# Attention with a quarter of the softmax row sums made by TensorE in 128x32 column tiles, and key/value generation's second half issued earlier

## The chip, the cores and the metric

The kernel runs on the eight NeuronCores of one Trainium2 chip, the same program on every core, each with its own share of the queries. The metric is the device time of the slowest core in microseconds. The cores exchange nothing during the kernel, so one core's trace tells how the time comes about.

## The reference

One encoder layer: a gated MLP mixer and a latent attention mixer in parallel, an output projection, and a convolutional gated MLP. The change lies in attention alone:

```python
D_MODEL, BATCH, SEQ, N_HEADS = 1024, 2, 8192, 8
Q_RANK, KV_RANK, QK_NOPE, QK_ROPE, V_DIM = 384, 256, 128, 64, 128

def mla_branch(c_q, c_kv, k_rope, positions, ...):
    q = rms_norm((rms_norm(c_q) @ w_uq) per head)          # 192 wide, last 64 rotated
    kv = (rms_norm(c_kv) @ w_ukv).reshape(B, S, N_HEADS, QK_NOPE + V_DIM)
    k = rms_norm(concat(kv[..., :128], k_rope))            # 192 wide, last 64 rotated
    def attend(q_blk):
        s = einsum('bqhd,bkhd->bhqk', q_blk, k) * scale
        p = softmax(s, axis=-1)
        return einsum('bhqk,bkhd->bqhd', p, v)
```

A core computes 2048 queries (and two at the borders, apart) against all 8192 keys of its sequence, for eight heads. Softmax needs, for each query, the sum of the exponentials over all keys.

## The kernel before, in words

Attention goes through 16 half heads `b` (head `h = b // 2`, 1024 queries each), and in each through 64 key blocks `kt` of 128 keys; `n = 64 * b + kt` numbers all 1024 blocks. Keys lie on the partitions of a score tile, queries along its 1024 columns, which take two PSUM banks. For each block:

- TensorE makes `scores(n)` with six matmuls over 64 rows each (L689 to L694): the lower and the upper 64 rows of the array work side by side, each for its own bank.
- ScalarE takes the exponential of the tile (L959) into one of six buffers `Pb` (`NP = 6`) in SBUF, bf16.
- TensorE multiplies it with the values, `values_1` (L709, L710) and `values_2` (L718, L719), two 64-row matmuls each, summed in banks 4 and 5 over the half head.
- VectorE adds two buffers at once, 2048 columns wide, into the float32 tile `accS` (`add_pair`). At the end of a half head `fold` adds its two halves to `accF`, TensorE's `sums` (L754, L755) multiply that with a float32 matrix of ones, which adds over the partitions, ScalarE's `inverse` makes the reciprocal by a logarithm and an exponential, and VectorE's `normalise` multiplies the output with it. `take_a` (ScalarE) and `take_b` (VectorE, L1440) copy the output out of banks 4 and 5.

Keys and values aren't kept for all heads. They are generated from the latent `kvnT` in groups `g` of 512 keys, 16 a head, by `make_1` (L727, L733) and `make_2` (L746, L749), ten matmuls each; ScalarE's `k_out` copies the keys out, VectorE's `v_out` the values (L1416), and SyncE sends two DMAs behind each. `GEN_AT` says at which `n` a group is made: every four blocks in the first half head, and from `n % 128 = 72` on every six or eight blocks for the next head, so that odd half heads have groups at kt 8, 14, ... 56 and even ones from the third on at kt 0, 6, ... 48. The last half head has none. `SUM_AT` puts the sums of a half head at kt 6 of the next.

All engines run programs in an order written out by hand, and semaphores tie them together. PSUM banks 0-1, 2-3 and 6-7 are a ring of three slots, used in turn by scores, generation and sums: the list `USER` has the users in TensorE's order, and `slot_free` makes a user wait until the one three places ahead of it has been read. TensorE's loop takes two blocks a step:

```python
for n in range(0, N_ALL, 2):
    make_1 (if n in GEN_AT); sums (if n in SUM_AT)
    scores(n + 3); values_1(n - 2); values_1(n - 1)
    make_2 (if n in GEN_AT)
    scores(n + 4); values_2(n - 2); values_2(n - 1)
```

ScalarE's exponential of block n waits for the scores, and for the values matmuls and the addition of block n - 6, whose buffer it overwrites.

Of the kernel before, what the change touches and what calls it, by code (L numbers as in the profile page):

```python
# [8 lines left out]
BF16 = mybir.dt.bfloat16  # L9
# [11 lines left out]
H = 8  # L21
# [58 lines left out]
_c = 0  # L80
# [11 lines left out]
def build():  # L92
# [38 lines left out]
    def sem(name):  # L131
        return es.enter_context(nc.semaphore(name))
# [70 lines left out]

    KT = mem.alloc(S, BF16, "B")
# [82 lines left out]
    a_tk, a_skn, a_red, a_nrm, a_rk = [sem("a_" + n) for n in ("tk", "skn", "red", "nrm", "rk")]  # L287
# [6 lines left out]
    p_oca, p_fold = sem("p_oca"), sem("p_fold")  # L294
# [35 lines left out]
    SUM_AT = {64 * b + 70: b for b in range(2 * H - 1)}  # L330
    TURN, USER = {}, []
# [6 lines left out]
    for _n in range(0, N_ALL, 2):  # L338
        _new = []
        if _n in GEN_AT:  # L340
            _new.append(("g", 16 * GEN_AT[_n][0] + GEN_AT[_n][1]))
        if _n in SUM_AT:
            _new.append(("b", SUM_AT[_n]))
        for _x in (_n + 3, _n + 4):
            if _x < N_ALL:
                _new.append(("s", _x))
        for _u in _new:
            TURN[_u] = len(USER)
            USER.append(_u)
# [130 lines left out]
    def pe_prog(e):  # L480
# [182 lines left out]
        def slot_free(kind, i):  # L663

            u = TURN[(kind, i)]
            if u >= 3:
                was, j = USER[u - 3]
                if was == "s":
                    e.wait_ge(p_exp, j + 1)
                elif was == "g":  # L670
                    e.wait_ge(k_ev, j + 1)
                    e.wait_ge(w_ev, j + 1)
                else:
                    e.wait_ge(p_ln, j + 1)
# [81 lines left out]

        for g in range(4):
            make_1(0, g)
            make_2(0, g)
# [3 lines left out]
        for n in range(0, N_ALL, 2):  # L763
            if n in GEN_AT:
                make_1(*GEN_AT[n])
            if n in SUM_AT:
                slot_free("b", SUM_AT[n])
                sums(SUM_AT[n], *ring("b", SUM_AT[n]))
            if n + 3 < N_ALL:
                scores(n + 3)  # L770
            if n > 0:
                values_1(n - 2)
                values_1(n - 1)
            if n in GEN_AT:
                make_2(*GEN_AT[n])
            if n + 4 < N_ALL:
                scores(n + 4)
            if n > 0:
                values_2(n - 2)
                values_2(n - 1)  # L780
# [176 lines left out]
    def act_prog(e):  # L957
# [106 lines left out]
        act(rstdk, rstdk, AF.Ln, scale=1.0 / 192.0, bias=epsc).then_inc(a_rk, 1)  # L1064
        e.wait_ge(a_rk, 1)
# [52 lines left out]
        for n in range(N_ALL):  # L1118
# [5 lines left out]
            if n >= NP:  # L1124
                e.wait_ge(p_pv, n - NP + 1)
                e.wait_ge(p_v2a, n - NP + 1)
                e.wait_ge(p_acc, (n - NP) // 2 + 1)
# [82 lines left out]
    def dve_prog(e):  # L1210
# [180 lines left out]
        e.memset(qrh[64:128, :], 0.0)  # L1391
        e.tensor_copy(out=qabs, in_=PB[0][:, 0:32]).then_inc(e_qab, 1)
# [25 lines left out]
        def add_pair(n):  # L1418
            b, kt = divmod(n, 64)
            i = n % NP  # L1420
            e.wait_ge(p_exp, n + 2)
            if kt == 0:
                if b > 0:
                    e.wait_ge(p_fold, b)
                e.tensor_copy(out=accS, in_=Pall[:, i * 1024:(i + 2) * 1024]).then_inc(p_acc, 1)
            else:
                e.wait_ge(p_acc, n // 2)
                tt(accS, Pall[:, i * 1024:(i + 2) * 1024], accS, ALU.add).then_inc(p_acc, 1)

        def fold(b):  # L1430
            e.wait_ge(p_acc, 32 * (b + 1))
# [19 lines left out]
        for n in range(0, N_ALL, 2):  # L1451
            b, kt = divmod(n, 64)
            if n in GEN_AT:
                v_out(*GEN_AT[n])
# [3 lines left out]
            add_pair(n)  # L1458
# [449 lines left out]
```

## Time and profile before

| | |
|---|---|
| median of three runs | 2862.02 us (2859.27 to 3147.2) |
| the profiled execution, its own time | 2863.1 us |
| its span on the slowest core (core 2) | 2861.6 us |
| spans of the eight cores | 2841.6 to 2861.6 us |
| busy: TensorE, VectorE, ScalarE, GpSimd | 2525.0, 2023.9, 1650.3, 484.5 us |
| granted TensorE clock, mean | 0.964 |

A span is the time from the first to the last instruction; the execution's own time lies 1.5 us over it. PE is TensorE's matmuls, PEld its weight loads, DVE VectorE, ACT ScalarE. An instruction's busy time is its record's length; a matmul's end is modelled, and its record overlaps the next one's. L959 and L1222 are helpers through which many operations go, so their shapes tell them apart.

### The profile page before, as it was taken

How to read it: one execution, taken by the hardware profiler on the slowest of the kernel's cores; microseconds unless marked ns; L12 is line 12 of the kernel's file. 1: busy time of each engine (PE TensorE's matmuls, PEld its weight loads, DVE VectorE, ACT ScalarE, POOL GpSimd, SP SyncE). 2: the span in 40 equal slices, each digit the busy share in tenths (PEclk: the TensorE clock that was granted, in tenths of full speed). 3: DMA queues.
4: the chain of work that ended last, by engine and by line, in shares of the span. 5: the costliest groups of instructions: out<-in, count | busy, mean ns of one | idle time of the engine just before them, and what ended most of it. 6: DMA issues, size and time to landing. Idle time of an engine off the chain costs nothing.

```text
span 2861.6 us, 58710 instructions; the slowest of 8 cores (2841.6 to 2861.6 us)
## 1 busy us (share of the span) xinstructions
PE 2525.0 (88%) x19562; PEld 1249.5 (44%) x19562; DVE 2023.9 (71%) x1789; ACT 1650.3 (58%) x1815; POOL 484.5 (17%) x431
## 2 busy tenths in 40 slices
PE   3876777999999999999999999798599989989989
PEld 1332235555454554545455454344244434444434
DVE  3766685999999999999999999745111157734871
ACT  2753573888888888888888888632011124412430
POOL 3632170000000000000000000024222223421440
PEclk9998897999999999999999999899799999999999
DMA  8853102000000000000000003110733234574645
GB/s 137 128 131 126 41 1 52 18 16 16 11 16 11 17 15 13 17 11 15 13 17 17 11 15 68 29 50 1 103 30 30 44 82 55 72 113 86 74 65 120
DMA packets 152138, 134.75 MB, mean 47 GB/s; under 512 B 42672, under 2 KB 131888, under 8 KB 151600
## 3 DMA queue, kind: packets, MB, share of 16 engines
q0 software_dynamic: 100480, 66.89, 18.3%
q1 hardware_dynamic: 51376, 64.11, 7.8%
q8 instruction: 176, 2.88, 0.4%
q14 instruction: 106, 0.87, 0.1%
HBM read 159.57 MB, written 13.11 MB: 60 GB/s over the span
## 4 chain that ended last, share of the span: by engine, by line
PE 44%; DVE 36%; issue 10%; DMA 5%; ACT 4%; POOL 1%; DVEq 1%; SPq 0%; ACTq 0%; POOLq 0%
DVE big L1222 27%; PE psum L319 25%; DVE big L1213 5%; PE psum L949 5%; ACT big L959 4%; DMA big<-wup 2%; PE psum L689 2%; PE psum L709 2%; PE psum L693 2%; PE psum L691 2%; PE psum L718 2%; DVE big L1306 1%; DMA big<-wC 1%; DVE big L1416 1%; DMA big<-posp 1%
## 5 line engine op out<-in xcount | busy, mean ns | idle before, releaser
L959 ACT ACTIVATE big<-psum,big 128x1024 bf16<-128x1024 f32 (+3 forms) x1143 | 1197.5, 1113 | 353.6 <-PE psum L319 281.9
L319 PE MATMUL psum<-big 128*128 128x512 bf16 (+3 forms) x5510 | 1049.1, 346 | 222.8 <-ACT big L959 47.9
L1222 DVE TENSOR_TENSOR big<-big 128x2048 f32<-128x2048 bf16 (+4 forms) x558 | 1195.6, 2145 | 65.7 <-ACT big L959 13.3
L319 PEld LDWEIGHTS psum<-big 128*128 128x128 bf16 x5510 | 464.5, 99 | 795.1 <-issue 316.6
L959 ACT ACTIVATE big<-psum 128x1024 bf16<-128x1024 f32 (+7 forms) x461 | 318.3, 713 | 587.6 <-PE psum L319 428.0
L689 PE MATMUL psum<-big 64*128 64x512 bf16 x1024 | 386.4, 377 | 38.9 <-DVE big L1416 25.6
L1222 DVE TENSOR_TENSOR big<-psum,big 128x512 f32<-128x512 f32 (+2 forms) x170 | 96.2, 600 | 416.0 <-ACT big L959 228.3
L690 PE MATMUL psum<-big 64*128 64x512 bf16 x1024 | 389.6, 380 | 0.0
L692 PE MATMUL psum<-big 64*128 64x512 bf16 x1024 | 386.4, 377 | 0.0
L694 PE MATMUL psum<-big 64*128 64x512 bf16 x1024 | 386.3, 377 | 0.0
L693 PE MATMUL psum<-big 64*128 64x512 bf16 x1024 | 385.8, 377 | 0.0
L691 PE MATMUL psum<-big 64*128 64x512 bf16 x1024 | 385.7, 377 | 0.0
L1213 DVE SCALAR_TENSOR_TENSOR big<-psum,big 128x1023 f32<-128x1023 f32 (+5 forms) x435 | 355.4, 842 | 34.9 <-ACT big L959 11.8
L1639 POOL TENSOR_TENSOR big<-big 128x512 bf16<-128x512 f32 (+7 forms) x227 | 257.5, 1151 | 545.3 <-DVE big L1222 246.6
L709 PE MATMUL psum<-big 64*128 64x512 bf16 x1024 | 304.9, 378 | 25.9 <-DVE big L1440 25.3
L718 PE MATMUL psum<-big 64*128 64x512 bf16 x1024 | 305.2, 378 | 0.7 <-PE psum L710 0.7
L710 PE MATMUL psum<-big 64*128 64x512 bf16 x1024 | 305.3, 378 | 0.0
L719 PE MATMUL psum<-big 64*128 64x512 bf16 x1024 | 305.3, 378 | 0.0
L1645 POOL DMA_DIRECT2D big<-wC x8 | 4.2, 562 | 1309.0 <-PE psum L749 1309.0
L959 ACT ACTIVATE big<-big 128x512 f32<-128x512 f32 (+6 forms) x182 | 146.0, 819 | 92.9 <-DVE big L1222 53.6
L689 PEld LDWEIGHTS psum<-big 64*128 64x128 bf16 x1024 | 96.1, 94 | 201.6 <-issue 147.6
L709 PEld LDWEIGHTS psum<-big 64*128 64x128 bf16 x1024 | 95.8, 94 | 133.5 <-issue 37.1
(97 smaller groups left out, 2262.2 us busy)
## 6 DMA issues: line engine op xcount, KB each, us to landing
big<-wup POOLq DMA_DIRECT2D x44, 512.0 KB, 6.3
big<-big SPq DMA_DIRECT2D x320, 64.0 KB, 2.0
big<-xkv POOLq DMA_DIRECT2D x12, 1024.0 KB, 18.7
big<-wdn POOLq DMA_DIRECT2D x16, 704.0 KB, 8.8
big<-xkv SPq DMA_DIRECT2D x4, 2048.0 KB, 9.5
big<-xq SPq DMA_DIRECT2D x4, 2048.0 KB, 17.9
out<-big SPq DMA_DIRECT2D x16, 512.0 KB, 8.0
xn_keep<-big SPq DMA_DIRECT2D x4, 1024.0 KB, 10.1
```

The lines of the kernel that those rows point to most:

```text
L319: inst = e.matmul(out, lhsT=l, rhs=rh, start=(i == 0), stop=(i == len(pairs) - 1))
L689: e.matmul(sa, lhsT=RT[LO, ks], rhs=QR[LO, h, qx], start=True, stop=False, skip_group_check=True)
L690: e.matmul(sb, lhsT=RT[HI, ks], rhs=QR[HI, h, qx], start=True, stop=False, skip_group_check=True)
L691: e.matmul(sa, lhsT=KT[LO, ks], rhs=QN[LO, h, qa], start=False, stop=False, skip_group_check=True)
L692: e.matmul(sb, lhsT=KT[HI, ks], rhs=QN[HI, h, qc], start=False, stop=False, skip_group_check=True)
L693: e.matmul(sa, lhsT=KX[LO, ks], rhs=QX[LO, h, qx], start=False, stop=True, skip_group_check=True).then_inc(p_sa, 1)
L694: e.matmul(sb, lhsT=KX[HI, ks], rhs=QX[HI, h, qx], start=False, stop=True, skip_group_check=True).then_inc(p_s, 1)
L709: e.matmul(PB[4], lhsT=VV[LO, ks], rhs=Pb[n % NP][LO, 0:512], start=first, stop=False, skip_group_check=True).then_inc(p_v1a, 1)
L718: e.matmul(PB[5], lhsT=VV[LO, ks], rhs=Pb[n % NP][LO, 512:1024], start=False, stop=end, skip_group_check=True).then_inc(p_v2a, 1)
L959: return e.activation(out=out, in_=in_, func=func, **kw)
L1213: return e.scalar_tensor_tensor(out=out, in0=in0, scalar=scalar, in1=in1, op0=op0, op1=op1)
L1222: return e.tensor_tensor(out=out, in0=in0, in1=in1, op=op)
```

## The change

Three things:

1. `make_2` is issued right after the first scores of its step, ahead of `values_1`.
2. In each half head the blocks 8-11, 22-25, 40-43 and 56-59 are left out of VectorE's pair additions (4 of every 16 blocks). For each such group of four, TensorE's new `columns` runs at the head of the step that begins four blocks after the group's first: eight matmuls of 512 columns with the weights `ones32`, a 128x32 matrix with ones in its first column and zeros elsewhere, each into its own 32 PSUM partitions, so that block i's sums over the keys stand in partition 32 i and zeros in the others. They take a slot of the ring. VectorE's `add_columns` adds the slot, 1024 columns, to the first half of `accS`. The exponential that overwrites a buffer of such a block waits for `p_col` where it waited for `p_acc`.
3. VectorE's order in a step: `fold` and `take_b` first, then `add_columns`, then `v_out`, then the pair addition. Before, `v_out` came first.

One semaphore (`a_rk`) is merged into another to make room for `p_col`.

```diff
+    ones32 = mem.alloc(32, BF16, "B")
...
+    COL = [64 * _b + _i for _b in range(2 * H) for _i in (8, 22, 40, 56)]
+    COL_AT = {_m + 4: _m for _m in COL}
+    COL_NO = {_m + _i: _c for _c, _m in enumerate(COL) for _i in range(4)}
+    ACC_NO, FOLD_AT = {}, []
+    for _n in range(0, N_ALL, 2):
+        if _n % 64 == 0 and _n > 0:
+            FOLD_AT.append(len(ACC_NO))
+        if _n in COL_AT:
+            ACC_NO[("c", COL_AT[_n])] = len(ACC_NO)
+        if _n not in COL_NO:
+            ACC_NO[_n] = len(ACC_NO)
+    FOLD_AT.append(len(ACC_NO))
...
+        if _n in COL_AT:
+            _new.append(("c", COL_AT[_n]))
...
+                elif was == "c":
+                    e.wait_ge(p_acc, ACC_NO[("c", j)] + 1)
...
+        def columns(m):
+            ba, bb = ring("c", m)
+            slot_free("c", m)
+            e.wait_ge(p_exp, m + 4)
+            for i in range(4):
+                qs = slice(32 * i, 32 * i + 32)
+                p = Pb[(m + i) % NP]
+                e.matmul(PB[ba][qs, :], lhsT=ones32, rhs=p[:, 0:512], start=True, stop=True)
+            for i in range(4):
+                qs = slice(32 * i, 32 * i + 32)
+                p = Pb[(m + i) % NP]
+                inst = e.matmul(PB[bb][qs, :], lhsT=ones32, rhs=p[:, 512:1024], start=True, stop=True)
+                inst.then_inc(p_col, 1)
+
...
         for n in range(0, N_ALL, 2):
+            if n in COL_AT:
+                columns(COL_AT[n])
             if n in GEN_AT:
                 make_1(*GEN_AT[n])
             if n in SUM_AT:
@@ -768,11 +801,11 @@
                 sums(SUM_AT[n], *ring("b", SUM_AT[n]))
             if n + 3 < N_ALL:
                 scores(n + 3)
+            if n in GEN_AT:
+                make_2(*GEN_AT[n])
             if n > 0:
                 values_1(n - 2)
                 values_1(n - 1)
-            if n in GEN_AT:
-                make_2(*GEN_AT[n])
...
             if n >= NP:
                 e.wait_ge(p_pv, n - NP + 1)
                 e.wait_ge(p_v2a, n - NP + 1)
-                e.wait_ge(p_acc, (n - NP) // 2 + 1)
+                if n - NP in COL_NO:
+                    e.wait_ge(p_col, 4 * COL_NO[n - NP] + 4)
+                else:
+                    e.wait_ge(p_acc, ACC_NO[(n - NP) // 2 * 2] + 1)
...
+        e.memset(ones32[:, 1:32], 0.0)
+        e.memset(ones32[:, 0:1], 1.0)
...
+        def add_columns(m):
+            ba, bb = ring("c", m)
+            e.wait_ge(p_col, 4 * COL_NO[m] + 4)
+            e.wait_ge(p_acc, ACC_NO[("c", m)])
+            tt(accS[:, 0:1024], psum[:, ba * 512:(ba + 2) * 512], accS[:, 0:1024], ALU.add).then_inc(p_acc, 1)
+
...
         for n in range(0, N_ALL, 2):
             b, kt = divmod(n, 64)
-            if n in GEN_AT:
-                v_out(*GEN_AT[n])
             if kt == 0 and b > 0:
                 fold(b - 1)
                 take_b(b - 1)
-            add_pair(n)
+            if n in COL_AT:
+                add_columns(COL_AT[n])
+            if n in GEN_AT:
+                v_out(*GEN_AT[n])
+            if n not in COL_NO:
+                add_pair(n)
             if n - 6 in SUM_AT:
                 normalise(SUM_AT[n - 6])
```

TensorE, a step without generation in the first half head: first before, where the last values of a step are followed by the scores of the next.

```order
L718 MATMUL psum<-big 128x512
L719 MATMUL psum<-big 128x512
L689 MATMUL psum<-big 128x512 [waits p_exp]
L690 MATMUL psum<-big 128x512
L691 MATMUL psum<-big 128x512
```

Now, at block 26 of that half head, where the group of blocks 22 to 25 is summed (L735 and L736 are `values_2`, L706 to L711 the scores, L781 and L785 `columns`):

```order
L735 MATMUL psum<-big 128x512
L736 MATMUL psum<-big 128x512
L781 MATMUL psum<-big 32x512 [waits p_exp]
L781 MATMUL psum<-big 32x512 x3
L785 MATMUL psum<-big 32x512 x4
L706 MATMUL psum<-big 128x512 [waits p_exp]
L707 MATMUL psum<-big 128x512
```

Eight matmuls, each with its weights, have come in between the values and the scores.

TensorE, the second half of a generation step, before (L693 and L694 end the first scores, L709 and L710 are `values_1`, L746 and L749 `make_2`):

```order
L693 MATMUL psum<-big 128x512
L694 MATMUL psum<-big 128x512
L709 MATMUL psum<-big 128x512 [waits p_exp,p_v2a,p_pv]
L710 MATMUL psum<-big 128x512
L709 MATMUL psum<-big 128x512 [waits p_exp]
L710 MATMUL psum<-big 128x512
L746 MATMUL psum<-big 128x128 [waits k_h1,w_h1]
L746 MATMUL psum<-big 128x128 x3
L749 MATMUL psum<-big 128x512
L746 MATMUL psum<-big 128x128 x4
L749 MATMUL psum<-big 128x512
L689 MATMUL psum<-big 128x512 [waits p_exp,k_ev,d_kx0]
```

And now (L763 and L766 are `make_2`, L726 and L727 `values_1`):

```order
L710 MATMUL psum<-big 128x512
L711 MATMUL psum<-big 128x512
L763 MATMUL psum<-big 128x128 [waits k_h1,w_h1]
L763 MATMUL psum<-big 128x128 x3
L766 MATMUL psum<-big 128x512
L763 MATMUL psum<-big 128x128 x4
L766 MATMUL psum<-big 128x512
L726 MATMUL psum<-big 128x512 [waits p_exp,p_v2a,p_pv]
L727 MATMUL psum<-big 128x512
L726 MATMUL psum<-big 128x512 [waits p_exp]
L727 MATMUL psum<-big 128x512
```

`make_2` has moved ahead of four values matmuls; the second scores of the step stand behind both, as before.

VectorE, from the end of an odd half head into the next head, before (128x2048 additions are `add_pair`, L1416 `v_out`, 128x1024 with p_sum `fold`, L1440 `take_b`, L1425 the first pair's copy, 128x1024 with p_inv `normalise`):

```order
L1416 CAST big<-psum 128x512 [waits w_mm]
L1222 TENSOR_TENSOR big<-big 128x1024 [waits p_acc,p_sum]
L1440 COPY big<-psum 128x512 [waits p_v2a,p_o]
L1425 CAST big<-big 128x2048 [waits p_exp,p_fold]
L1222 TENSOR_TENSOR big<-big 128x2048 [waits p_exp,p_acc] x2
L1416 CAST big<-psum 128x512 [waits w_mm]
L1222 TENSOR_TENSOR big<-big 128x2048 [waits p_exp,p_acc] x4
L1222 TENSOR_TENSOR big<-big 128x1024 [waits p_inv,p_oca,p_oc]
```

And now (L1454 is `v_out`, L1484 `take_b`, L1463 the first pair's copy, the addition with psum among its inputs `add_columns`):

```order
L1258 TENSOR_TENSOR big<-psum,big 128x1024 [waits p_col,p_acc]
L1258 TENSOR_TENSOR big<-big 128x2048 [waits p_exp,p_acc] x2
L1258 TENSOR_TENSOR big<-big 128x1024 [waits p_acc,p_sum]
L1484 COPY big<-psum 128x512 [waits p_v2a,p_o]
L1454 CAST big<-psum 128x512 [waits w_mm]
L1463 CAST big<-big 128x2048 [waits p_exp,p_fold]
L1258 TENSOR_TENSOR big<-big 128x2048 [waits p_exp,p_acc] x2
L1454 CAST big<-psum 128x512 [waits w_mm]
L1258 TENSOR_TENSOR big<-big 128x2048 [waits p_exp,p_acc]
L1258 TENSOR_TENSOR big<-psum,big 128x1024 [waits p_col,p_acc]
L1258 TENSOR_TENSOR big<-big 128x2048 [waits p_exp,p_acc]
L1258 TENSOR_TENSOR big<-big 128x1024 [waits p_inv,p_oca,p_oc]
```

The value copy of the group at kt 0 has gone behind `fold` and `take_b`, and two pair additions have given way to one of 1024 columns.

## Rows read from the trace of the kernel before

**Rows 1.** Stretches: start and end, us, busy us (count) by engine, clock, DMA share, GB/s.
```profile
475.00:1835.20 1360.20, 1288.61 (x12770) 684.65 (x12772) 1261.04 (x680) 1169.99 (x1194) 4.24 (x8) 0.99 0.08 17
```
**Rows 2.** Groups of instructions, attention: busy us, mean ns, idle before.
```profile
L1222 DVE TENSOR_TENSOR big<-big 128x2048 f32<-128x2048 bf16 x494 | 1131.2, 2290 | 45.5 <-ACT big L959 7.5
L959 ACT ACTIVATE big<-psum,big 128x1024 bf16<-128x1024 f32 x1024 | 1071.4, 1119 | 67.2 <-DVE big L1222 27.9 <-PE psum L694 15.7 <-PE psum L719 13.7
...
L1416 DVE CAST big<-psum 128x512 bf16<-128x512 f32 x125 | 85.8, 686 | 50.5 <-PE psum L746 50.5
...
L1222 DVE TENSOR_TENSOR big<-big 128x1024 f32<-128x1024 f32 x15 | 18.3, 1221 | 1.3 <-DVE big L1222 1.2
```
**Rows 3.** Order of time, last half head: start us, length us, instruction, count, idle before.
```profile
1794.75 35.83 DVE L1222 TENSOR_TENSOR big<-big 128x2048 f32<-128x2048 bf16 x15
...
1801.93 2.12 ACT L959 ACTIVATE big<-psum,big 128x1024 bf16<-128x1024 f32 x2 [0.28 <-DVE big L1222]
...
1800.79 0.37 PE L689 MATMUL psum<-big 64*128 64x512 bf16 x1
1800.80 0.39 PE L690 MATMUL psum<-big 64*128 64x512 bf16 x1
1801.01 0.37 PE L691 MATMUL psum<-big 64*128 64x512 bf16 x1
...
1801.87 0.38 PE L689 MATMUL psum<-big 64*128 64x512 bf16 x1
...
1803.18 0.37 PE L689 MATMUL psum<-big 64*128 64x512 bf16 x1
```
**Rows 4.** Order of time, TensorE: second half of a generation, then scores.
```profile
1162.46 0.22 PE L746 MATMUL psum<-big 64*128 64x128 bf16 x1
...
1162.90 0.38 PE L689 MATMUL psum<-big 64*128 64x512 bf16 x1
```
**Rows 5.** Order of time, TensorE: sums and the scores behind them, even half head.
```profile
1170.52 1.12 PE L754 MATMUL psum<-big 128*128 128x512 f32 x2
1171.49 1.02 PE L755 MATMUL psum<-big 128*128 128x512 f32 x2
1172.44 0.39 PE L689 MATMUL psum<-big 64*128 64x512 bf16 x1
...
1175.12 0.37 PE L689 MATMUL psum<-big 64*128 64x512 bf16 x1 [0.97 <-DVE big L1416]
```
**Rows 6.** An odd half head's first values, and the stretch that it lies in.
```profile
1250.46 0.58 PE L709 MATMUL psum<-big 64*128 64x512 bf16 x1 [2.36 <-DVE big L1440]
...
1249.00:1334.00 85.00, 80.21 (x805) 43.58 (x806) 77.79 (x43) 72.34 (x73) 0.00 (x0) 0.98 0.06 14
```
**Rows 7.** The page's groups of instructions: VectorE additions with one PSUM operand.
```profile
L1222 DVE TENSOR_TENSOR big<-psum,big 128x512 f32<-128x512 f32 (+2 forms) x170 | 96.2, 600 | 416.0 <-ACT big L959 228.3
```
**Rows 8.** Order of time, TensorE after attention: full 128-row matmuls.
```profile
2299.63 3.19 PE L319 MATMUL psum<-big 128*128 128x512 bf16 x14
```
**Rows 9.** Order of time: a matmul, and a weight load on the same 64 rows.
```profile
1099.91 0.38 PE L693 MATMUL psum<-big 64*128 64x512 bf16 x1
1099.91 0.09 PEld L718 LDWEIGHTS psum<-big 64*128 64x128 bf16 x1
```
**Rows 10.** Order of time: the last matmul of scores, and the exponential behind it.
```profile
1102.18 0.38 PE L694 MATMUL psum<-big 64*128 64x512 bf16 x1
...
1102.85 5.54 ACT L959 ACTIVATE big<-psum,big 128x1024 bf16<-128x1024 f32 x5 [0.38 <-PE psum L694]
```
**Rows 11.** Waits in attention: who waited for whom, us, times, longest.
```profile
PE psum L689 <- DVE big L1416: 25.6, 56, 1.0
PE psum L709 <- DVE big L1440: 25.3, 15, 2.4
...
PE psum L727 <- ACT big L959: 6.8, 7, 1.0
...
PE psum L689 <- DMA big<-big: 1.4, 2, 1.0
```

More of the change, by code:

```diff
@@ L286, in build @@
     a_t, a_u, a_rt, a_sqr, a_krs, a_krc = [sem("a_" + n) for n in ("t", "u", "rt", "sqr", "krs", "krc")]
-    a_tk, a_skn, a_red, a_nrm, a_rk = [sem("a_" + n) for n in ("tk", "skn", "red", "nrm", "rk")]
+    a_tk, a_skn, a_red, a_nrm = [sem("a_" + n) for n in ("tk", "skn", "red", "nrm")]
     b_q, b_sqq, b_cq, b_ssq, b_E = [sem("b_" + n) for n in ("q", "sqq", "cq", "ssq", "E")]
@@ L293, in build @@
     d_qx, d_kx = sem("d_qx"), [sem("d_kx%d" % i) for i in range(2)]
-    p_oca, p_fold = sem("p_oca"), sem("p_fold")
+    p_oca, p_fold, p_col = sem("p_oca"), sem("p_fold"), sem("p_col")
     p_s, p_exp, p_pv, p_acc, p_sa, p_v1a, p_v1b, p_v2a = [sem("p_" + n) for n in ("s", "exp", "pv", "acc", "sa", "v1a", "v1b", "v2a")]
@@ L1063, in act_prog @@
         e.wait_ge(a_nrm, 1)
-        act(rstdk, rstdk, AF.Ln, scale=1.0 / 192.0, bias=epsc).then_inc(a_rk, 1)
-        e.wait_ge(a_rk, 1)
+        act(rstdk, rstdk, AF.Ln, scale=1.0 / 192.0, bias=epsc).then_inc(a_nrm, 1)
+        e.wait_ge(a_nrm, 2)
         act(rstdk, rstdk, AF.Exp, scale=-0.5, bias=lnsc)
@@ L1426, in add_pair @@
             else:
-                e.wait_ge(p_acc, n // 2)
+                e.wait_ge(p_acc, ACC_NO[n])
                 tt(accS, Pall[:, i * 1024:(i + 2) * 1024], accS, ALU.add).then_inc(p_acc, 1)
+        def add_columns(m):
[3 more added lines that the diff above has]
+            tt(accS[:, 0:1024], psum[:, ba * 512:(ba + 2) * 512], accS[:, 0:1024], ALU.add).then_inc(p_acc, 1)
         def fold(b):
-            e.wait_ge(p_acc, 32 * (b + 1))
+            e.wait_ge(p_acc, FOLD_AT[b])
             if b > 0:
```

## The prediction

> **What bounds the kernel now.** I read the table by stretches first, then the groups of instructions over attention, then single instructions in order of time, then the chain of waits. Attention runs from 475.0 to 1835.2 us, 1360.2 of the 2861.6 us span, with TensorE at a granted clock of 0.99, VectorE busy 1261 us, ScalarE 1170 us and TensorE 1289 us [rows 1]. These shares don't say who sets the pace, since a matmul's record (0.38 us) is longer than the distance to the next one. The pace is read from starts. In the last half head, where keys and values are no longer generated, 15 additions of VectorE take 35.83 us from the first start to the last end, at 2.29 us each [rows 2, 3]: one starts every (35.83 - 2.29) / 14 = 2.396 us, without an idle entry. TensorE starts scores at 1800.79, 1801.87 and 1803.18 [rows 3]: 1.08 us for one key block of 10 matmuls, then 1.31. The 0.24 us too much is the wait for the exponential, which itself waits for a buffer that the addition gives back. So a pair of blocks takes VectorE 2.396 us, TensorE 2.156 and ScalarE, at one start each 1.0 us, 2.0: VectorE is the bound, by 11% over TensorE.
>
> How much of attention is TensorE's own work? 1024 blocks x 1.078 = 1104. The second half of generating one 512-column group goes from 1162.46 to the scores at 1162.90 [rows 4], 0.44 us; the first half has the same matmuls, so 0.88, and 124 of them in this stretch give 109. The float32 sums take 1170.52 to 1172.44 [rows 5], 1.92 us; 15 give 29. Together 1242. The other 118 us are waits and up to 8 us of slow clock: at the odd half-head boundaries TensorE stands 2.36 us before the first values, then its clock is at 1.2 GHz for a while (records of 0.58 instead of 0.38 us; the stretch of 85 us shows 0.98, and five of fifteen such do: 5 x 85 x 0.02 = 8) [rows 6]. These 118 us are all that a relieved VectorE can give back. Whatever the change adds to TensorE is taken from them.
>
> **The change, part by part.**
>
> Taken from VectorE: in every 64 blocks 8 of the 32 pair additions, 8 x 2.396 = 19.2 us. Added: 4 additions of a PSUM tile of 128x1024 float32. No row has this shape. 512 columns with one PSUM operand take 0.60 us [rows 7], twice that is 1.20; 1024 columns in SBUF take 1.22 [rows 2]. With the 0.1 us between dependent additions (2.396 - 2.29), 1.3 each, 5.2. Net -14 us of about 80: VectorE leaves the bound and TensorE, now at 2.156 us a pair, is the next. ScalarE, 1170 / 16 = 73 us in 64 blocks, is not.
>
> Added to TensorE: 64 groups of 8 matmuls of 128x32 by 512. Nothing in the trace shows a column tile. The nearest rows are two: the 64-row tiles, where two matmuls start 0.01 us apart and each pair takes 0.215 us [rows 3], and the full 128-row matmul, 14 in 3.19 us, 0.216 each after another [rows 8]. If four column tiles run side by side, a group is 2 x 0.215 = 0.43 us; if they run one by one, 8 x 0.216 = 1.73. The array's division changes before and after the group. The nearest rows: the sums go over from 64 rows to 128 and back, and their four matmuls take 1.92 us where four of 2 x 0.215 would take 1.72 [rows 5]: 0.2 for both changes, and I take 0.25 us. I take the side-by-side case, as the same engine does it with rows: 0.68 us a group, 44 us in all (0.60 to 0.80; one by one 1.98, 127 us).
>
> Here a rule speaks against the change. The row: the weights of the next lower-half values matmul are loaded at 1099.91, at the very start of a matmul on the same 64 rows [rows 9]; loads are not held back by a matmul on their rows. The Trainium skill, "TensorE: Matmul & The Clock Gate", Part 3, says that a weight load overlaps matmuls in flight only when its row group differs; all four column tiles share all rows, and by that rule the eight would go one by one at best. By the same section's span formula, four tiles take one matmul and 12 ns, an estimate of about 0.46 us for both banks. The row and the formula point to side by side, the rule to one by one, which is the second rival.
>
> The wait that the groups bring: ScalarE's exponential of block m+6 overwrites the buffer of block m. Before, it waited for the addition; now it waits for the group's matmuls, which stand at the head of step m+4. Take that step's start as 0. The last column matmul starts at about 0.4. From the start of a last matmul to the exponential it releases are 1102.18 to 1102.85, 0.67 us [rows 10]; with fewer waits to go through, 0.55. So the exponential runs from about 0.95 to 2.06, and TensorE starts 0.14 us after such an end (1801.93 + 1.11 = 1803.04, then 1803.18) [rows 3], at 2.20. That is the second scores of the step, which uses the slot of block m+6. Without the wait it would start at 0.68 + 0.65 + 0.43 = 1.76. So 0.44 us a group, 28 us (0.3 to 0.6: 19 to 38). The addition from PSUM ends near 2.3, and its slot is wanted only at 3.3: free. It puts the next pair addition 1 us late, and at 0.24 us a pair it stays inside the reserve of the six buffers, which is why I add little below.
>
> What stays of the old waits, per kind:
> - Odd half heads, generation after the sums: it takes the slot of the sums and waits for a logarithm that stands behind an exponential. Seven waits, 6.8 us of idle [rows 11], and one like it in the last half, with latencies 9 us, unchanged.
> - Even half heads, the step with generation and sums: today 0.97 us of idle for the value copy [rows 5] and some 0.7 more for the logarithm. The second half of generation comes 0.43 us sooner; I work out 0.7 + 0.85, 11 us in seven.
> - Even boundaries: the value copy now stands behind the copy of the finished output, which waits for the last values matmul. In a step with generation it starts at 0.44 + 0.65 + 0.44 + 0.43 + 0.65 + 0.22 = 2.83 of 3.04; copy from 3.35 to 4.03, value copy to 4.65, scores at 4.78: 1.7 us each, 12 in seven.
> - Odd boundaries (eight): VectorE no longer comes late with the fold, so the 2.36 us [rows 6] (25.3 in fifteen [rows 11]) shrink to 0.2 + 0.68 - 0.65 and latencies, 0.45, then 0.5 behind ScalarE's copy: 8 us. The slow clock goes with them.
> - The remaining generation steps: 25.6 us of waits for the value copy today [rows 11]. Once moved up, the half is done 1.1 us before its slot is wanted, a copy is 0.68 [rows 2], and it stands in front of the addition. It costs something only where VectorE is still behind after normalising: 10 us. With the start of the stretch, 13.
>
> Moving the second half up by itself adds no instruction; the two transfers of keys behind each group, on SyncE's queue, start up to 0.4 us sooner, and TensorE waits for them 1.4 us in all today [rows 11], so they cost nothing. The extra ones tile, its two fills and the renamed semaphore cost under 1 us.
>
> Sum of attention: 1242 + 44 + 28 + 9 + 11 + 12 + 8 + 13 = 1367, against 1360.2. So the 118 us of waits become 72 of columns and their wait and 53 of waits that were never VectorE's rate. From the profiled execution, 2861.6 + 7, plus the 1.5 us that its own time (2863.1) lies over its span, 2870; it lies 1 us over the median of the runs. Between ends of about 2835 and 2895 I take **2866**: no change. About 2% (57 us) is what a measurement of this kernel can tell from no change.
>
> **The rivals.**
>
> 1. *Faster: the waits dissolve.* If the exponential after a group catches up without holding the scores (28 us less), if a group is 0.60 us (5 less), and if the boundary waits overlap with each other (10 to 15 less), attention is about 1320: 2820. For it: ScalarE has 0.15 us in hand in every pair. Against: the order of the slots is fixed, so an exponential that ends at 2.06 holds one particular scores. Chance 0.15; a twentieth of all cases goes below 2805.
>
> 2. *Slower: column tiles don't overlap.* One by one, a group costs 1.98 us instead of 0.68, and the exponential behind it is as late, so the wait stays about 0.4: 64 x 1.3 = 83 us more, 2950. With weights holding up half of it, two at a time, 0.43 us more a group, 2894 to 2900. From 0.77 us more a group (49 / 64) the kernel is slower by over 2%. For it: no row has column tiles, and the loads for them share rows. Against: rows 3 and 9. Chance 0.22, of which 0.12 over 2919.
>
> 3. *VectorE stays the bound.* If the PSUM addition took 2.3 us as the wide ones do, VectorE would still be at 80 - 10 = 70 us in 64 blocks, under TensorE's 80. This only moves the waits of generation: 5 to 10 us, inside the range. Chance 0.05, near 2875.
>
> The forecast itself has 0.58.
>
> **How the numbers follow.** The range must leave out no more than 2 in 10: from 2822, in the middle of the first rival, to 2925, which takes in the half-overlapped case but not the full one. That leaves 0.07 below and 0.12 above. Faster by over 2% (under 2805) 0.06, slower by over 2% (over 2919) 0.14, within 0.80.
>
> **What would show it.** The pair additions should number 368 (31 x 16 = 496 less 128), with 64 new ones of 1.2 us. The scores should start every 1.08 us in plain steps, without the extra 0.24. Column matmuls in fours 0.01 to 0.05 us apart confirm the 0.43; eight at 0.216 confirm rival 2. After each group the second scores should start about 0.4 us late, released by ScalarE. The wait of 2.36 us before the first values of odd halves and the half-clock stretches should be gone; an even boundary should stand for some 1.7 us at the scores. The prediction is wrong if a group with its wait is far from 1.1 us, or if waits nobody had before turn up in the generation steps.

## The result: half a per cent slower, and where the time went

The changed kernel takes 2871.7 us (median; 2865.8 to 2882.2) against 2855.7 us (2853.2 to 2862.0) of the kernel before, run beside it; the ratio is estimated at 1.0049, 95% interval 1.0027 to 1.0071. That is clear of noise and well inside 2%. The profiled execution took 2871.7 us, its slowest core's span is 2870.1 us; the forecast for it was 2870, and 2866 for the median. (Times and ratios here are of executions in which both dies ran at the same clock, of the eight of each kernel here five.)

The stretches and groups of the changed kernel, attention from the first scores to the last exponential, in the columns of [rows 1] and [rows 2]; L1258 is now the helper of VectorE's additions, L992 ScalarE's, L706 the scores' first matmul, L781 and L785 the column matmuls:

```profile
474.00:1846.00 1372.00, 1311.22 (x13281) 679.79 (x13280) 1054.72 (x617) 1180.63 (x1194) 4.23 (x8) 1.00 0.08 17
```

```profile
L1258 DVE TENSOR_TENSOR big<-big 128x2048 f32<-128x2048 bf16 x367 | 840.5, 2290 | 31.3 <-ACT big L992 1.3 <-DVE big L1258 0.5
...
L1258 DVE TENSOR_TENSOR big<-psum,big 128x1024 f32<-128x1024 f32 x64 | 78.4, 1225 | 203.0 <-PE psum L785 203.0
...
L781 PE MATMUL psum<-big 128*32 128x512 bf16 x256 | 25.6, 390 | 0.2 <-issue 0.2
L785 PE MATMUL psum<-big 128*32 128x512 bf16 x256 | 24.9, 379 | 0.0
...
L785 PEld LDWEIGHTS psum<-big 128*32 128x32 bf16 x256 | 6.8, 96 | 0.0
```

VectorE is relieved as planned: 1055 us busy instead of 1261 [rows 1], 368 wide additions (one record is missing), 64 from PSUM at 1.225 us. It now stands idle 203 us in front of these, waiting for TensorE, and that costs nothing. Yet attention is longer. The starts of the first and last scores of both kernels, before and after:

```profile
L689 PE MATMUL psum<-big x1024: 372/376/631, 475.0 to 1831.9; 64*128 64x512 bf16 x171
```

```profile
L706 PE MATMUL psum<-big x1024: 372/376/388, 474.0 to 1843.2; 64*128 64x512 bf16 x171
```

1356.9 us before, 1369.2 after, 12.3 more; the other cores show much the same (1356.6 to 1359.3, then 1367.9 to 1368.9). This span is the sharpest measure of what an edit does here, since it agrees within 3 us between the cores of an execution, while their whole spans differ by 20 and more, and I call it *attention* below. The longest record fell from 631 to 388 ns: no matmul of the scores runs at the slow clock any more, and the stretch shows 1.00 where [rows 1] had 0.99.

One column group: TensorE in order of time, its weight loads among it, then ScalarE, then VectorE:

```profile
1245.42 0.38 PE L735 MATMUL psum<-big 64*128 64x512 bf16 x1
1245.44 0.38 PE L736 MATMUL psum<-big 64*128 64x512 bf16 x1
1245.75 0.40 PE L781 MATMUL psum<-big 128*32 128x512 bf16 x4
...
1245.76 0.10 PEld L785 LDWEIGHTS psum<-big 128*32 128x32 bf16 x4
...
1245.98 0.39 PE L785 MATMUL psum<-big 128*32 128x512 bf16 x4
1246.30 0.39 PE L706 MATMUL psum<-big 64*128 64x512 bf16 x1
...
1247.17 0.38 PE L726 MATMUL psum<-big 64*128 64x512 bf16 x1
...
1247.81 0.37 PE L706 MATMUL psum<-big 64*128 64x512 bf16 x1 [0.26 <-ACT big L992]
...
1246.56 2.12 ACT L992 ACTIVATE big<-psum,big 128x1024 bf16<-128x1024 f32 x2 [0.66 <-PE psum L785]
...
1246.63 1.23 DVE L1258 TENSOR_TENSOR big<-psum,big 128x1024 f32<-128x1024 f32 x1 [2.95 <-PE psum L785]
```

Four matmuls start within 0.01 us and end together after 0.40: the column tiles run side by side. The next step would have begun at 1245.64 and its scores start at 1246.30, so a group costs 0.66 us. The second scores would follow the values at 1247.39 and start at 1247.81, 0.42 us late, because the exponential whose slot they take began only at 1246.56, released by the column matmuls. (The record's 0.26 idle is the 0.42 less the overhang of the record before.) Of 63 groups 38 show 0.42 to 0.46, 19 show 0.54 to 0.80 and six less than 0.35: 30 us in all.

The waits of TensorE in attention, to be held against [rows 11] and against this row of the kernel before:

```profile
PE psum L689 <- ACT big L959: 5.8, 12, 1.0
```

L1454 is the value copy, L1484 the output's copy:

```profile
PE psum L706 <- ACT big L992: 21.5, 59, 1.0
...
PE psum L706 <- DVE big L1454: 16.8, 21, 1.6
...
PE psum L744 <- ACT big L992: 6.8, 7, 1.0
PE psum L726 <- DVE big L1484: 6.0, 8, 0.8
...
PE psum L706 <- DMA big<-big: 4.8, 8, 1.1
```

The odd boundaries went from 25.3 us to 6.0, and the value copy's waits from 25.6 to 16.8; in their place stand 21.5 us behind ScalarE instead of 5.8, nearly all at the column groups.

The last row, 4.8 us where [rows 11] had 1.4, looks like key transfers that come late. Seven of its eight waits are something else. They are all at the second scores behind a column group, those of block 48 in even half heads. One of them, TensorE, then ScalarE, then the key transfer in flight (issue, and issue to landing of the two in this stretch):

```profile
1056.20 0.37 PE L706 MATMUL psum<-big 64*128 64x512 bf16 x1 [0.56 <-DMA big<-big]
...
1054.64 2.12 ACT L992 ACTIVATE big<-psum,big 128x1024 bf16<-128x1024 f32 x2 [0.53 <-PE psum L785]
...
1053.73 1.50 SPq L474 DMA_DIRECT2D big<-big  x1
...
DMA to landing us min/median/max: 2.9/3.0/3.1
```

This transfer, of the keys made at block 42, lands at 1056.6 or later, when the scores have begun. They don't need it: `GEN_AT` makes the keys of block 48 at block 28, and those made at block 42 serve from block 56 on. What the scores waited for is the exponential of block 46, which ended at 1055.75. The row names whatever touched the awaited semaphore last, here this transfer. So these seven belong to the waits behind the column groups. The eighth is at block 60 of the last even half head, 1.15 us where the kernel before waited 0.97.

Counted over all of TensorE's starts (the distance from the start before, less the 0.216 us pitch of its work), the gaps of core 2 are about 122 us before and 106 after, 17 of these at the two changes of tiling around each group. Sixteen us less of gaps and 28 more of column matmuls (64 x 0.43) make the 12 by which attention is longer.

### The profile page after: what moved, and what is told of

It reads as the page before. It is cut to its first block, busy times and chain, and to the rows that moved or that the text cites. A ratio compares the mean times of both kernels' runs of the same rounds, so it can differ in the third digit from the quotient of the medians.

```text
span 2870.1 us, 59554 instructions; the slowest of 8 cores (2846.5 to 2870.1 us)
## 1 busy us (share of the span) xinstructions
PE 2543.4 (89%) x19956; PEld 1246.6 (43%) x20074; DVE 1815.6 (63%) x1727; ACT 1660.6 (58%) x1815; POOL 483.5 (17%) x431
## 4 chain that ended last, share of the span: by engine, by line
PE 68%; DVE 11%; issue 7%; DMA 6%; ACT 5%; POOL 1%; SPq 0%; DVEq 0%; ACTq 0%; POOLq 0%; another core or an unknown queue 0%
PE psum L320 25%; PE psum L706 6%; PE psum L735 6%; PE psum L710 6%; PE psum L708 6%; PE psum L726 5%; ACT big L992 5%; PE psum L982 5%; DVE big L1249 5%; DVE big L1258 4%; DMA big<-wup 2%; PE psum L750 1%; PE psum L763 1%; DMA big<-big 1%; DVE big L1342 1%
## 5 line engine op out<-in xcount | busy, mean ns | idle before, releaser
L992 ACT ACTIVATE big<-psum,big 128x1024 bf16<-128x1024 f32 (+3 forms) x1143 | 1208.9, 1107 | 379.1 <-PE psum L320 278.6
L1258 DVE TENSOR_TENSOR big<-big 128x2048 f32<-128x2048 bf16 (+5 forms) x430 | 902.7, 2103 | 53.3 <-PE psum L320 10.5
L992 ACT ACTIVATE big<-psum 128x1024 bf16<-128x1024 f32 (+7 forms) x461 | 318.2, 713 | 563.8 <-PE psum L320 425.4
L1258 DVE TENSOR_TENSOR big<-psum,big 128x512 f32<-128x512 f32 (+3 forms) x234 | 174.7, 771 | 621.1 <-ACT big L992 232.8
L706 PE MATMUL psum<-big 64*128 64x512 bf16 x1024 | 385.3, 376 | 47.3 <-ACT big L992 21.5
L709 PE MATMUL psum<-big 64*128 64x512 bf16 x1024 | 385.4, 376 | 0.0
L711 PE MATMUL psum<-big 64*128 64x512 bf16 x1024 | 385.4, 376 | 0.0
L710 PE MATMUL psum<-big 64*128 64x512 bf16 x1024 | 384.9, 376 | 0.0
L726 PE MATMUL psum<-big 64*128 64x512 bf16 x1024 | 303.1, 376 | 6.5 <-DVE big L1484 6.0
L735 PE MATMUL psum<-big 64*128 64x512 bf16 x1024 | 302.9, 376 | 0.7 <-PE psum L727 0.7
L727 PE MATMUL psum<-big 64*128 64x512 bf16 x1024 | 303.4, 376 | 0.0
L736 PE MATMUL psum<-big 64*128 64x512 bf16 x1024 | 303.2, 376 | 0.0
L1692 POOL DMA_DIRECT2D big<-wC x8 | 4.2, 562 | 1319.1 <-PE psum L766 1319.1
L992 ACT ACTIVATE big<-big 128x512 f32<-128x512 f32 (+6 forms) x182 | 146.1, 819 | 91.0 <-DVE big L1258 51.2
L706 PEld LDWEIGHTS psum<-big 64*128 64x128 bf16 x1024 | 95.5, 93 | 223.0 <-issue 155.2
L982 PE MATMUL psum<-big 128*128 128x512 bf16 x658 | 146.8, 379 | 0.7
```

What stands on the lines that cost most here:

```text
L706: e.matmul(sa, lhsT=RT[LO, ks], rhs=QR[LO, h, qx], start=True, stop=False, skip_group_check=True)
L709: e.matmul(sb, lhsT=KT[HI, ks], rhs=QN[HI, h, qc], start=False, stop=False, skip_group_check=True)
L710: e.matmul(sa, lhsT=KX[LO, ks], rhs=QX[LO, h, qx], start=False, stop=True, skip_group_check=True).then_inc(p_sa, 1)
L711: e.matmul(sb, lhsT=KX[HI, ks], rhs=QX[HI, h, qx], start=False, stop=True, skip_group_check=True).then_inc(p_s, 1)
L726: e.matmul(PB[4], lhsT=VV[LO, ks], rhs=Pb[n % NP][LO, 0:512], start=first, stop=False, skip_group_check=True).then_inc(p_v1a, 1)
L735: e.matmul(PB[5], lhsT=VV[LO, ks], rhs=Pb[n % NP][LO, 512:1024], start=False, stop=end, skip_group_check=True).then_inc(p_v2a, 1)
```

## The experiments

All ratios are to the kernel before, run beside each; times are medians. Attention is read from the starts of the first and last scores, as above.

**1. Without columns.**

```diff
-    COL = [64 * _b + _i for _b in range(2 * H) for _i in (8, 22, 40, 56)]
+    COL = [64 * _b + _i for _b in range(2 * H) for _i in ()]
```

> The changed kernel with an empty list of column groups: VectorE adds all pairs again, generation's second half stays moved up, and the value copy stays behind fold and take_b. Theory (TensorE is the bound of the changed kernel; each column group costs it 0.65 us and holds the next scores 0.44 us more, and that is what ate the relief of VectorE): without columns VectorE is the bound again, one addition each 2.396 us, and the time is that of the kernel before less some of VectorE's 50 us of idle for the values' matmuls (27 waits, each up to 0.43 us shorter): 2848 to 2862 us, ratio to before 0.995 to 1.000. Rival (the new order is what costs, above all the value copy behind take_b at even boundaries): 2870 us or more, ratio 1.003 or more.

Measured: 2856.9 us, ratio 0.9978 (0.9950 to 1.0006), attention 1351.9 us:

```profile
L706 PE MATMUL psum<-big x1024: 372/376/631, 469.3 to 1821.2; 64*128 64x512 bf16 x171
```

The time alone can't be told from before, attention is 5 us shorter (4.3 of them in the first half head), and the slow clock is back (631 ns). The order of the changed kernel isn't what costs. Adding the columns to it makes attention 17 us longer.

**2. Columns with the old order**, and **3. the changed kernel with `make_2` alone put back.**

```diff
             if n + 3 < N_ALL:
                 scores(n + 3)
-            if n in GEN_AT:
-                make_2(*GEN_AT[n])
             if n > 0:
                 values_1(n - 2)
                 values_1(n - 1)
+            if n in GEN_AT:
+                make_2(*GEN_AT[n])
```

Run 2 also puts VectorE's `v_out` back ahead of `fold`, `take_b` and `add_columns`.

> Column groups as in the changed kernel, but generation's second half and the value copy back in their old places. Theory: the groups cost the same 1.09 us each; the even boundary's wait at the scores (1.77 us) falls to about 0.5 (9 us less in seven), the generation steps get 0.43 us later second halves (even sum steps 1.87 instead of 1.44 us of wait, and waits for the value copy in the other steps): in all 2865 to 2885 us, ratio 1.002 to 1.009. Rival (the new order costs more than the columns): under 2855, ratio under 0.998.

> The changed kernel with generation's second half back behind the first values matmuls, and nothing else undone (the value copy stays behind take_b and the column addition). It splits the run with columns only, whose attention was 20 us longer than the changed kernel's, of which some 8.5 us lie in the first half head, where a value copy stood in front of the column addition and both banks were waited for. Theory (the moved half is worth 0.4 us at each sum step and some tenths at steps where VectorE is behind; the rest was the copy in front of the column addition): attention 1378 to 1383 us against 1368.7, ratio to before 1.006 to 1.011, and no wait of 2.4 us in the first half head. Rival (the late half alone makes the 20 us): 1388 us or more, ratio 1.011 or more.

Measured: run 2 2899.3 us, ratio 1.0111 (1.0035 to 1.0186), attention 1391.0; run 3 2889.0 us, ratio 1.0107 (1.0079 to 1.0135), attention 1385.8.

```profile
L706 PE MATMUL psum<-big x1024: 372/376/631, 471.4 to 1862.4; 64*128 64x512 bf16 x171
```

```profile
L706 PE MATMUL psum<-big x1024: 372/376/387, 474.2 to 1860.0; 64*128 64x512 bf16 x171
```

Both expectations were too low, run 2's by 14 us in time, run 3's by 3 us of attention, though its ratio lies in the range. The moved half is worth 17 us next to columns (1385.8 - 1369.2). The changed order of VectorE is worth another 5, and these are two effects of opposite sign. In the first half head run 2 is 7.5 us longer than run 3: twice a group and a generation fall on one step there, the second scores need the columns' slot, and with the copy in front VectorE reached `add_columns` late. Behind each of the two waits of 2.28 us stand records of 0.63 us, the 631 ns above:

```profile
495.14 0.40 PE L706 MATMUL psum<-big 64*128 64x512 bf16 x1 [2.28 <-DVE big L1258]
```

In the even half heads behind it, run 2 is 0.45 us shorter each, about 3 us in all: there the value copy in front of `take_b` helps at the boundary.

A part of why the half is worth so much shows in ScalarE's waits for `make_2` (L766), whose key copy stands ahead of the next exponential in its order. Changed kernel, then run 3:

```profile
ACT big L992 <- PE psum L766: 75.1, 118, 2.6
```

```profile
ACT big L992 <- PE psum L766: 125.3, 124, 3.0
```

This row is 50 us longer, while ScalarE's other rows are 25 us shorter in all; how the 25 us that remain become 17 of TensorE's I did not follow step by step. Where VectorE sets the pace (run 1 against before) the same move and the new order of VectorE bring 5 together.

**4. Columns early.** Each group is issued two blocks sooner, between the step's two scores. The third group of a half head starts at block 38 instead of 40, so that none falls on a generation step behind the first half head.

```diff
-    COL = [64 * _b + _i for _b in range(2 * H) for _i in (8, 22, 40, 56)]
+    COL = [64 * _b + _i for _b in range(2 * H) for _i in (8, 22, 38, 56)]
-    COL_AT = {_m + 4: _m for _m in COL}
+    COL_AT = {_m + 2: _m for _m in COL}
...
             if n + 3 < N_ALL:
                 scores(n + 3)
+            if n in COL_AT:
+                columns(COL_AT[n])
```

> The changed kernel with each column group issued two blocks earlier and between the step's two scores instead of at the head of the step after (the third group moved from block 40 to 38, so that none falls on a generation step). The eight matmuls are the same. Theory (the exponential of block m+6 waits for the columns, and the scores of block m+8 wait for that exponential, 0.44 us a group): that wait goes, 64 x 0.44 = 28 us, the 0.65 stays: 2840 to 2850 us, ratio to before 0.991 to 0.997, and the second scores of a column step start without a gap. Rival (the six buffers or VectorE hold the exponentials anyway): ratio 1.003 to 1.006, with the gap turning up elsewhere.

Measured: 2840.2 us, ratio 0.9915 (0.9883 to 0.9946), attention 1339.2, which is 30.0 less than the changed kernel's; 28 were expected.

```profile
L706 PE MATMUL psum<-big x1024: 372/376/387, 476.8 to 1816.0; 64*128 64x512 bf16 x171
```

TensorE, one group:

```profile
1230.93 0.38 PE L706 MATMUL psum<-big 64*128 64x512 bf16 x1
...
1231.68 0.40 PE L781 MATMUL psum<-big 128*32 128x512 bf16 x4
1231.91 0.39 PE L785 MATMUL psum<-big 128*32 128x512 bf16 x4
1232.23 0.39 PE L726 MATMUL psum<-big 64*128 64x512 bf16 x1
...
1232.72 0.37 PE L706 MATMUL psum<-big 64*128 64x512 bf16 x1
```

The group still costs 0.65 us (1230.93 + 0.65 = 1231.58 would be the values, they come at 1232.23), and the scores behind start 0.49 us after the values, 0.06 later than the pitch. TensorE's waits for ScalarE at the scores fell from 21.5 us:

```profile
PE psum L706 <- ACT big L992: 8.0, 19, 1.0
```

The first scores behind a group start within 0.02 us of the pitch in 57 of 64 groups, and the gaps there add up to 4 us where the changed kernel had 30. So the 0.42 us was the exponential's wait for the columns. The rest of the 30.0 lies elsewhere: the odd boundaries' wait fell from 6.0 to 2.6 us, and two waits of 1.61 us for the value copy came up in the first half head, where a group and a generation still share a step.

**5. Columns in one tile.** The second rival of the prediction, as a kernel. The second bank's matmuls are changed in the same way, and VectorE adds 32 partitions:

```diff
-                e.matmul(PB[ba][qs, :], lhsT=ones32, rhs=p[:, 0:512], start=True, stop=True)
+                e.matmul(PB[ba][0:32, :], lhsT=ones32, rhs=p[:, 0:512], start=(i == 0), stop=(i == 3))
```

> The changed kernel, but the four blocks of a group are summed one after another into the same 32 partitions (start at the first, stop at the fourth), so that the column tiles can't run side by side; VectorE adds 32 partitions of 1024 columns. The result is the same. This builds the second rival of the prediction. Theory: a group costs TensorE 8 x 0.216 + 0.22 = 1.95 us instead of 0.65, all of it on the path: 64 x 1.3 = 83 us more, 2950 to 2965 us, ratio 1.031 to 1.037. Rival (a group lies beside waits and costs little): under 2900, ratio under 1.014.

Measured: 2946.9 us, ratio 1.0291 (1.0206 to 1.0376), attention 1444.9.

```profile
1239.96 0.38 PE L735 MATMUL psum<-big 64*128 64x512 bf16 x1
...
1240.28 1.04 PE L781 MATMUL psum<-big 128*32 128x512 bf16 x4
1241.15 1.03 PE L785 MATMUL psum<-big 128*32 128x512 bf16 x4
1242.11 0.39 PE L706 MATMUL psum<-big 64*128 64x512 bf16 x1
```

The group now takes 1.93 us (next step due at 1240.18). Attention is 75.7 us longer, 1.18 a group: the 1.27 more of the matmuls less 0.1 of a wait that shrank to 0.33 in the typical group. All of a group's length lies on the path. The time is a little under the 2950 to 2965 us that I expected.

**6. Two groups instead of four.**

```diff
-    COL = [64 * _b + _i for _b in range(2 * H) for _i in (8, 22, 40, 56)]
+    COL = [64 * _b + _i for _b in range(2 * H) for _i in (8, 40)]
```

> The changed kernel with two column groups in a half head (blocks 8 to 11 and 40 to 43) instead of four, all else equal. Theory (each group costs 0.65 us of TensorE and 0.44 us of wait, and VectorE needs only part of the relief): 32 x 1.09 = 35 us less than the changed kernel, attention (first to last scores) 1369 to 1334 us, 2840 to 2858 us, ratio to before 0.993 to 0.999, the upper end if VectorE falls behind over the 14 pair additions between two groups. Rival (VectorE needs all four groups): it is the bound again and the time is that of before or more, ratio 1.000 to 1.005.

Measured: 2875.2 us (from two executions, 2872.0 and 2878.3), ratio 1.0053 (1.0030 to 1.0076), attention 1367.1 instead of 1334. Here my theory failed and its rival held. In the last half head, TensorE's scores and VectorE's additions:

```profile
1801.46 0.38 PE L706 MATMUL psum<-big 64*128 64x512 bf16 x1
...
1802.78 0.37 PE L706 MATMUL psum<-big 64*128 64x512 bf16 x1
1803.86 0.38 PE L706 MATMUL psum<-big 64*128 64x512 bf16 x1
...
1805.17 0.37 PE L706 MATMUL psum<-big 64*128 64x512 bf16 x1
```

```profile
1789.55 26.25 DVE L1258 TENSOR_TENSOR big<-big 128x2048 f32<-128x2048 bf16 x11
```

1.32 and 1.08 us between scores, 2.396 us an addition ((26.25 - 2.29) / 10): VectorE's pace again. The odd boundaries wait again, with the slow clock behind them:

```profile
PE psum L726 <- DVE big L1484: 17.5, 8, 2.4
```

By its mean VectorE isn't the bound, the third busy time in this row, 1155 of 1368 us:

```profile
468.00:1836.00 1368.00, 1296.16 (x13020) 681.47 (x13016) 1155.11 (x647) 1185.35 (x1192) 4.24 (x8) 1.00 0.07 17
```

But between two groups 14 additions go by, each 0.24 us slower than TensorE's pair, and `normalise` adds 1.2. By that estimate VectorE falls 3.4 to 4.6 us behind, more than six buffers can lend, and the additions above, one behind another without an idle entry, show it behind.

**7 to 10. The way to a faster kernel.** Run 7 is run 4 with the value copy of block 0 in front of `fold` and `take_b`. Run 8 adds an earlier logarithm:

```diff
+            if n - 2 in SUM_AT:
+                inverse(SUM_AT[n - 2], ring("b", SUM_AT[n - 2])[0])
             if n - 2 in GEN_AT:
                 k_out(*GEN_AT[n - 2])
...
             if n - 3 in SUM_AT:
-                inverse(SUM_AT[n - 3], ring("b", SUM_AT[n - 3])[0])
+                inverse_2(SUM_AT[n - 3])
```

In run 8 `inverse` issues the logarithm alone and `inverse_2` its exponential. Run 9 has three groups, at blocks 8, 30 and 50; run 10 moves those of the first half head to 8, 28 and 52.

> The columns issued early (as in the run before), and the value copy of a group at block 0 put back in front of fold and take_b; in all other steps the order stays. Theory: the 1.77 us that the scores stand at each of the seven even boundaries fall to about 0.5 us at the first values: 9 us less than with the columns early alone, attention 1338.5 to about 1330 us, ratio 0.986 to 0.991. Rival (the wait only moves to the first values, which need take_b): no change, ratio 0.991 or more.

> As the run before, and ScalarE takes the logarithm of the sums right after the exponential of block 8, one block earlier and ahead of the key copy, its second half where it was. The slot of the sums comes free a micro second sooner. Theory: the 1.15 us wait of the generation step after the sums (eight odd half heads) and the 0.73 us at the scores of block 11 (seven even ones) go: 14 us less, attention about 1316 us, ratio 0.981 to 0.987. Rival (the exponential of block 9, now a micro second later, holds the scores instead): attention 1325 us or more.

> As the run before, with three column groups a half head (from blocks 8, 30 and 50) instead of four. Theory: 16 groups less at 0.65 us, attention 10 us shorter, ratio 0.977 to 0.984. Rival (VectorE falls behind over up to nine pair additions, 0.24 us each, and the exponentials wait for buffers again): attention the same or longer than in the run before, with gaps of 0.24 us at the scores before a group.

> The kernel with three early column groups, early logarithm and value copy first at boundaries, with the groups of the first half head moved to blocks 8, 28 and 52, where none falls on a generation step. Theory: the 1.62 us at the scores and 0.55 us at the columns of that half head's second group go, 2 us: attention 1309 us, 2805 us, ratio 0.977 to 0.984. Rival (VectorE is behind by then and the wait reappears): 1311 us.

| run | ratio (95%) | attention, us | less than the run before it | expected |
|---|---|---|---|---|
| 4 columns early | 0.9915 (0.9883 to 0.9946) | 1339.2 | 30.0 | 28 |
| 7 copy first | 0.9917 (0.9899 to 0.9935) | 1335.9 | 3.3 | 9 |
| 8 early logarithm | 0.9832 (0.9811 to 0.9853) | 1319.1 | 16.8 | 14 |
| 9 three groups | 0.9817 (0.9797 to 0.9836) | 1311.2 | 7.9 | 10 |
| 10 first half head | 0.9837 (0.9809 to 0.9864) | 1309.6 | 1.6 | 2 |

Run 7 is a miss. The wait for the value copy fell, but a good part came back at the first values, as its rival said; it gained 0.45 us at an even boundary, as much as the same copy did between runs 3 and 2. Waits of run 4, then of run 7:

```profile
PE psum L706 <- DVE big L1454: 17.8, 16, 1.6
...
PE psum L726 <- DVE big L1484: 2.6, 7, 0.4
```

```profile
PE psum L726 <- DVE big L1484: 6.8, 14, 0.6
...
PE psum L706 <- DVE big L1454: 6.6, 9, 1.4
```

Run 8 takes away the wait behind the logarithm that the prediction had called unchanged; the row of the generation step (L744 behind ScalarE, 6.8 us) is gone, and the exponential moved back by 1 us brought TensorE no new wait for ScalarE at the scores (3.2 us instead of 8.0). Runs 9 and 10 can't be told apart by their times; both are some 1.7% faster than the kernel before and faster than the changed one.

## Why the prediction held

The mechanism is the one forecast: VectorE leaves the bound, and what it gives back goes into the column matmuls and a wait behind them. The size was too small. Attention was to be 7 us longer (1367 against 1360.2) and is 12 longer (1372.0); the median was to be 4 us over the one before (2866 and 2862) and is about 0.5% or 14 us over it. That the profiled execution came so near, 2871.7 for 2870, is partly luck: the rest of the kernel was 3 us shorter in it. So was the sign, since the forecast difference of a few us was much smaller than the range. By its steps:

- *VectorE leaves the bound, TensorE takes over*: right. 2.396 us an addition is still its pace, but scores now start at TensorE's, and 203 us of idle stand before the PSUM additions.
- *A group costs 0.68 us, side by side*: 0.66, with the two changes of tiling at 0.11 and 0.12. Run 5 shows what the other answer would have cost. The Trainium skill, "TensorE: Matmul & The Clock Gate", Part 3, in its list of what overlaps, lets a weight load overlap only with matmuls in flight of another row group. Here the loads for the second four matmuls start at 1245.76, 0.01 us behind the start of the first four on the same 128 rows, so the trace disagrees with that as a rule for column tiles. With its span formula, one matmul and some 4 ns a tile, the trace agrees: 0.39 us a record and 0.40 for the four.
- *0.44 us of wait a group behind the exponential, 28 us*: 0.42 in the typical group but up to 0.80 in a third of them, 30 us in all. Run 4 takes 25 of these away.
- *The PSUM addition 1.2 us*: 1.225.
- *Odd boundaries 0.95 us*: 0.94. *Slow clock gone*: yes. *Even boundaries 1.7*: 1.77. *Even sum steps 1.55*: 0.71 + 0.73 = 1.44. *The logarithm's wait unchanged*: 6.8 us in 7 before and after.
- *Key transfers cost nothing*: right but for 0.2 us at one place; the row that seems to say otherwise names the wrong engine in seven of its eight waits.
- *Generation steps and the start of the stretch 13 us*: mis-sized, 16 by the distances from start to start on core 2, mostly in steps of 0.2 to 0.5 us behind late value copies and in the first half head. With the 2 us more behind the groups this is most of the 5 us by which attention came out longer than the sum.

What no run settles is the rest of the kernel: the executions of the changed kernel differ by 16 us among themselves, more than the 8.5 us that the two profiled spans differ.

## What to carry to other kernels

Work taken from a bound engine is paid out only up to the pace of the next one, and here the 118 us that TensorE stood waiting were the whole budget; 42 of them went into the new matmuls and 30 into a wait that the new matmuls' place created. Ask of each added operation not only what it costs but which buffer its result sets free, who wants that buffer, and whether the operation can be issued earlier: the same eight matmuls two blocks sooner turned half a per cent lost into 0.85% won. And a mean rate under the bound isn't enough for an engine fed through a few buffers: with two groups VectorE was busy 84% of the time and still set the pace in long stretches, since the lag between two groups was longer than six buffers last. Last, a wait row names the last event on a semaphore, not always the cause: before blaming a transfer, compare its landing with the start of what is said to have waited.

## What the runs showed of the hardware

- Four 128x32 tiles with 512 columns each start within 0.01 us and end after 0.40 us; the same four into one tile take 1.04. A weight load of 128x32 takes 93 to 96 ns on average, no less than one of 64x128 (94).
- Going from 64-row tiles to 128x32 and back costs 0.11 and 0.12 us beyond the pitch.
- An addition with a float32 PSUM operand of 1024 columns takes 1.225 us, as one from SBUF does.
- Of the seven idle stretches of 2.3 to 2.4 us before an odd half head's values, five were followed by records of 0.63 us at 1.2 GHz (granted clock 0.50 from 1251 to 1253 us) in the kernel before, five in run 1 and two in run 6; both waits of 2.28 us in the first half head of run 2 were. In the changed kernel, whose longest idle entry at the scores or values of attention is 1.6 us, no such record is left and the clock shows 1.00 over 1372 us.
- TensorE started scores 0.14 us behind the end of the exponential they waited for in plain steps, and 0.36 to 0.44 us behind it at block 48 of even half heads, where they wait for two more semaphores that had long been set.
